# Asking for the fourth expert's weights before the second's in a mixture-of-experts decoder step

**Profiler page.** The page is one execution under the profiler, slowest core; times in us unless marked ns, Lnnn a source line. Parts: engine busy times, 40 slices in busy tenths (PEclk is TensorE's granted clock), DMA queues, the critical chain, the costliest instruction groups (busy, mean ns, idle before and its releaser), DMA issues.

```text
span 1093.3 us, 11967 instructions
## 1 busy us (share of the span) xinstructions
PE 1043.3 (95%) x3676; PEld 514.5 (47%) x3676; DVE 459.8 (42%) x1286; ACT 166.0 (15%) x405; POOL 398.0 (36%) x459
## 2 busy tenths in 40 slices
PE   5999999899998899999999999999999989996995
PEld 4777555555554344444444444444444434432442
DVE  4201222435377534343444343443434334344783
ACT  4110023310121011111110111111111101112231
POOL 5000411200034534454444454545454534451131
PEclk9999999999999999999999999999999999998998
DMA  9032240420332999999999999999999989968911
GB/s 288 15 88 77 78 144 17 116 68 20 96 110 109 403 406 374 380 409 377 404 401 386 400 402 379 408 390 386 405 369 396 396 334 391 382 225 261 412 68 77
DMA packets 87011, 296.59 MB, mean 271 GB/s; under 512 B 19130, under 2 KB 29562, under 8 KB 68261
## 3 DMA queue, kind: packets, MB, share of 16 engines
q1 hardware_dynamic: 67501, 258.14, 62.0%
q0 software_dynamic: 19456, 37.83, 9.3%
HBM read 281.80 MB, written 36.73 MB: 291 GB/s over the span
## 4 chain that ended last, share of the span: by engine, by line
PE 89%; DVE 4%; DMA 3%; issue 1%; POOL 1%; ACT 1%; SPq 0%; DVEq 0%; POOLq 0%; ACTq 0%
PE bank L2153 30%; PE bank L1786 21%; PE bank L2135 16%; PE bank L2150 5%; PE bank L2196 5%; PE bank L1792 3%; PE bank L2132 2%; PE bank L2163 1%; DMA arena<-y_dram 1%; DMA mixpj<-in_ex_w 1%; PE bank L1872 1%; PE bank L1882 1%; PE bank L1919 1%; PE bank L2076 1%; DMA x<-in_x_prompt 1%
## 5 line engine op out<-in xcount | busy, mean ns | idle before, releaser
L860 POOL DMA_INDIRECT arena<-xs_dram,slot x236 | 253.6, 1074 | 307.7 <-DVE slot L1623 240.9
L2135 PE MATMUL bank<-ring,arena 128*128 128x512 f32 x256 | 117.7, 603 | 0.0
L2153 PE MATMUL bank<-mixpj,arena 128*128 128x512 f32 x256 | 114.3, 600 | 1.0 <-DMA mixpj<-in_ex_w 1.0
L2153 PE MATMUL bank<-ring,arena 128*128 128x512 f32 x256 | 112.6, 593 | 1.2 <-DVE arena L1637 1.2
L2153 PE MATMUL bank<-arena 128*128 128x512 f32 x256 | 112.5, 592 | 0.0
L1684 DVE SCALAR_TENSOR_TENSOR arena<-bank,gate,arena 128x256 f32<-128x256 f32 x56 | 27.1, 484 | 192.2 <-issue 152.5
L1786 PE MATMUL bank<-xT,ring 128*128 128x288 f32 x384 | 93.4, 406 | 0.0
L1786 PEld LDWEIGHTS bank<-xT,ring 128*128 128x128 f32 x384 | 72.9, 190 | 20.5 <-issue 0.5
L1637 DVE STREAM_TRANSPOSE arena<-arena 128x1024 f32<-128x1024 f32 x58 | 72.0, 1242 | 16.9 <-DMA arena<-xs_dram,slot 12.1
L1072 ACT ACTIVATE arena<-bank 128x256 f32<-128x256 f32 x56 | 21.5, 384 | 360.8 <-PE bank L2153 305.2
L2153 PEld LDWEIGHTS bank<-mixpj,arena 128*128 128x128 f32 x256 | 48.0, 192 | 55.9 <-issue 55.9
(11 more groups left out here) (372 smaller groups left out, 1178.2 us busy)
## 6 DMA issues: line engine op xcount, KB each, us to landing
arena<-in_ex_w SPq DMA_DIRECT2D x96, 1024.0 KB
ring<-in_ex_w SPq DMA_DIRECT2D x64, 1024.0 KB
mixpj<-in_ex_w SPq DMA_DIRECT2D x32, 1024.0 KB
arena<-y_dram SPq DMA_DIRECT2D x16, 1024.0 KB, 11.6
ring<-in_w_in SPq DMA_DIRECT2D x5, 2048.0 KB, 8.7
ring<-in_w_out SPq DMA_DIRECT2D x2, 2048.0 KB, 8.2
ring<-in_w_ple_gate SPq DMA_DIRECT2D x2, 2048.0 KB, 20.6
arena<-xs_dram,slot POOLq DMA_INDIRECT x236
```

The lines of the kernel that those rows point to most:

```text
L860: pool.indirect_dma_start(xg[b][:, 256 * a:256 * a + 256], None, xs_quarter, bass.IndirectOffsetOnAxis(slot[k][:, a:a + 1], 0), bounds_che ...
L2135: ins = pe.matmul(bank[5 + half][:, :], hT[:, c, :], w2s[m % 4][:, c, n], start=(c == 0), stop=(c == 1))
L2153: ins = pe.matmul(bank[2][:, :], xgT[b][:, c, :], w13[m % 4][:, :, wc, :], start=(c == 0), stop=(c == KT - 1))
```

**Starting point.**

| what | before |
|---|---|
| median of 3 runs | 1093.19 us |
| profiled execution, its own time | 1095.09 us |
| span of the profiled execution | 1093.3 us |
| TensorE matmuls (PE), busy | 1043.3 us, 95% |
| DMA rate over the span | 271 GB/s |
| chain that ended last | PE 89%, DVE 4%, DMA 3% |
| one transfer of an expert's weights | 1024.0 KB (1.05 MB), three to an expert |

**Computes.**

```python
def block(args):
    xb, gb = args
    hb = jax.nn.silu(jnp.einsum('nd,edf->nef', xb, ex_w1)) * jnp.einsum('nd,edf->nef', xb, ex_w3)
    return jnp.einsum('nef,efd->nd', hb * gb[..., None], ex_w2)
routed = lax.map(block, (x.reshape(N // blk, blk, D), gates.reshape(N // blk, blk, E))).reshape(N, D)
shared = jnp.einsum('nf,fd->nd', jax.nn.silu(x @ sh_w1) * (x @ sh_w3), sh_w2)
return routed + shared
```

**Patch.** The fourth expert's load (m = 3) moves from the loop behind the two waits into the one ahead of them. The second expert's load stays behind the waits, alone. Nothing else is changed.

```diff
             sp.wait_ge(s_order, 2)
-            for m in (0, 2):
+            for m in (0, 2, 3):
                 e = expert(m)
                 load13(m, e)
                 load2(m, e)
             after(sp, "sh", NT - 1)
             sp.dma_start(w_pj, w_ple_proj[0].rearrange("(c p) n -> p c n", p=P)).then_inc(s_pj, 16)
             sp.wait_ge(s_np, 1)
             passes = sp.value_load(np_i[0:1, 0:1], min_val=1, max_val=PASSES)
             after(sp, "y", NT - 1, 0)
             wait_drained(sp, "pT", NT - 1)
-            for m in (1, 3):
-                e = expert(m)
-                load13(m, e)
-                load2(m, e)
+            e = expert(1)
+            load13(1, e)
+            load2(1, e)
```

**Forecast.** The load queue was taken to set the pace only at TensorE's wait for the second expert: 1093.2 us plus 7.9 for the longer wait plus 0.4 for the clock gives 1101.5 us, range 1097.5 to 1104.5.

**Outcome.** New time over old: 1.0084, so slower.

The changed kernel takes 1103.59 us (median of five runs, 1100.1 to 1105.07) against 1093.19 us: 1.0084 times as long, 95% interval 1.0068 to 1.0101. The profiled execution has a span of 1101.8 us against 1093.3. The runs of the changed kernel spread over 5 us, those of before timed with them over 0.6; but 15 further runs of the kernel before, timed with the first experiments, spread from 1090.80 to 1095.27 us. The two kernels' times do not overlap.

The account below looks back on a forecast made before the run.

Parts of the forecast that it names:

- No idle DMA time to fill: Before the second expert's request at 366.5 us: DMA engines already busy, share 1.03 and 1.01, backlog some 0.9 MB.
- Served in order, by bytes: SyncE's load queue: the second expert's landing ten microseconds after its request fits transfers served in the order asked.
- The size of the wait: TensorE before the second expert's step: 3.15 MB at about 400 GB/s adds 7.9 us, from 1.0 to 8.9 us.
- The clock dip: Second step's block: a longer idle stretch may cost up to 2 us more or hide the dip; 0.4 us added.
- Nothing gives it back: After the wait TensorE is busy 110.00 us of 110.00, so the time lost there is not recovered.
- The way named for the other side: Transfers not in order or DMA with more to give: 1.02 us wait goes, 1092.2 us; faster by over 0.2%: chance 0.03.

Follow-up runs that it names:

- the first experiments: The first four follow-up runs, each with its own edit, timed beside the kernel before on the same chip; that kernel took 1092.96 us (median of 15 runs).

**Why the prediction was right.**

The main cause of the measured outcome: the fourth expert's 3.15 MB stand ahead of the second expert's weights in a queue that is served in order, so that TensorE waits 9.59 us for the second expert instead of 1.02. Of the rest of the 10.4 us between the two medians the greater part, in the traces, is the clock of TensorE, which falls in that wait: the products behind it take 10.17 us instead of 8.82.

- **No idle DMA time to fill.** The prediction read from the DMA share (1.03 and 1.01 from 354 us on) that an earlier request could only lengthen a queue. That held: 412 and 400 GB/s after, 417 and 395 before, in the windows from 354 to 366.5 us.
- **Served in order, by bytes.** With two thirds of the fourth expert's load early the wait was 6.37 us, between the 1.02 of before and the 9.59 of the change; with the fourth asked for only after the first step the kernel took 1092.83 us and with the third and fourth exchanged 1093.07 us, both no different from before. The Trainium skill ("DMA: Bandwidth & Descriptors", section "Queues, rings and completion order") says that each DMA engine takes descriptors in the order of a queue's ring and switches in turn between queues. This case's traces agree. Moving the fourth expert's request, in the kernel before, from 2.1 to 7.7 us behind the second's left the wait at 1.34 us against 1.02, and bytes ahead cost 2.5 to 2.7 us per MB. The second step's token gather, which is on GpSimd's queue, was held up only a little by the longer queue of SyncE: from the issue of its last quarter to VectorE's use of it 7.1 us passed (362.30 to 369.38) against 6.3 before (364.17 to 370.42), 0.8 us more, where the second expert's weights came 8.8 us later.
- **The size of the wait.** The prediction said 7.9 us more (3.15 MB at 0.4 MB per us); measured are 8.57. One more token gather falls into the longer wait (GpSimd issues it from 374.92 us on, before the weights land; before, from 376.54 us on, just as they had), and its bytes share the same DMA engines. That this makes the difference of 0.7 us was not tested.
- **The clock dip.** The prediction added 0.4 us for it; this term was mis-sized. The block behind the wait grew by 1.34 us in the trace (8.66 to 10.00 us from its start to the next group's), at a granted clock of 0.50 for some 6 us of it, the lower level of 1.2 GHz. With the wait filled by ten extra matmuls whose result is not used the clock stayed at 1.00 and the block took 7.13 us. The Trainium skill ("TensorE: Matmul & The Clock Gate", "Part 1: The HAM clock gate") says that the clock follows how busy the array has been; the traces agree, with 1.00 in the filled wait and 0.50 in the empty one. That growth compares one execution of each kernel, though. The trace of before had a dip as well; with the fourth expert asked for only after the first step the trace had none, behind a wait of 1.34 us, and the block took 7.13 us. So what the dip adds is 1.3 us against an execution that has one and 3.0 us against one that has none. Such dips may be a part of the spread of the times, which for the kernel before alone reaches from 1090.80 to 1095.27 us; that was not followed run by run.
- **Nothing gives it back.** The prediction argued that TensorE is busy throughout the loop. That is so from 500 to 610 us (busy 110 of 110 us before, at a clock of 1.00); over the whole loop some paired steps wait too. There is a second reason: the DMA engines stand still too, at 4 and 0 GB/s from 390 to 394 us, since all four buffers are full until the second step's products are done. The lead that they might have built up in the wait can't be stored, and these later waits are as long as before (3.1 and 3.2 us).

The sum from the traces, 8.57 us of wait, 1.34 of clock and 0.24 of a later start of the first step's transposes (1.12 us of waiting ahead of them against 0.88; VectorE reaches the values they need later, behind the token gather that came 0.8 us later), is 10.15 us; the medians differ by 10.4, and so do the two traces from the first step's first product to the end. The two spans differ by 8.5 only, because the profiled execution of before was itself 1.9 us longer than its median (1095.09 against 1093.19), with a granted clock of 0.93 from 200 to 220 us where the changed kernel's profile has 1.00. So the predicted 1101.5 us, reckoned from the median with 8.3 us on top, came out 2.1 us too low, within its range.

The way named for the other side, a second expert that lands no later and so saves the wait of 1.02 us, did not come about: it lands 8.8 us later, counted from its request.

**What to carry to other kernels.**

Loads on one queue are a schedule: ask for them in the order in which they are needed, and before one is moved ahead, look whether the DMA engines are idle there and what is needed before it lands. A load that may not be asked for early, because its buffer is still in use, should find no more bytes ahead of it than its slack covers; here 3.15 MB cost 8.6 us of waiting. But an empty queue is no aim either where the rest of the kernel moves data at nearly full rate: with the third expert's load behind the second's as well, the engines stood partly idle ahead of the second expert; its wait went, and the kernel took 1098.77 us, as later steps waited 7.7 us more. That those waits are for weights that come late was not shown.

**What the runs showed of the hardware that was not expected.**

- One 128x512 matmul in 32-bit floats leaves two records 0.43 us apart in the trace: 19 of them gave 38 records in 16.47 us, 0.87 us each at full clock. Counting records as instructions mis-sizes a filling by two. The 16 and 8 matmuls of a step by which the kernel before was described are such records, too: by the program it has 8 matmuls with w1 and w3, and 4 with w2.
- Emptying the queue early went with a loss at the far end: with the third expert's load moved behind the waits as well, 2.6 MB less were moved from 360 to 370 us, and six paired steps between 500 and 900 us waited 10.9 us instead of 3.2; the kernel took 1098.77 us although its first three steps were 3.0 us faster.
- A dip of TensorE's clock (0.50 for some 6 us of a block) cost 3.0 us in that block (10.17 against 7.13), yet over half of that was not to be had back on the whole: with the dip prevented by ten extra matmuls, the waits ahead of the paired steps were 1.7 us longer in the traces. The medians with and without them, 1103.59 and 1101.34 us, are too near for a verdict.
